# GLA keys ahead of the gate's chain, the last RG-LRU root and scan inside head 0, and the diagonal products in one lot

### What is the reference?

```python
xn = rms_norm(x, norm_mix_pre); z = xn @ w_in
# B: RG-LRU.  C: gated linear attention (GLA), 4 heads, d_k 128, d_v 256
a = exp(log_a); u = sqrt(-expm1(2.0 * log_a)) * i * xc      # the root
h = associative_scan(a1 * a2, a2 * b1 + b2)                 # the scan
y_lru = gelu(lg) * h
log_a = log_sigmoid(glr @ gate_up + b_gate) / GLA_TAU       # the gate's chain
bcum = cumsum(log_a)
q_t = qc * exp(bcum); k_t = kc * exp(-bcum); k_end = kc * exp(b_last - bcum)
o = (causal(q_t k_t^T) v) + q_t S;  S = decay * S + k_end^T v
mix = sum_b(sigmoid(gate_b) * (y_b @ w_branch[b])) @ w_out
x = x + rms_norm(mix, norm_mix_post)
hn = rms_norm(x, norm_mlp_pre)
x = x + rms_norm(square(relu(hn @ w_up)) @ w_down, norm_mlp_post)
```

### What was edited?

On ScalarE, the cast for the units up to `gq` 3 goes ahead of the last block's gate chain, the last root goes from before the GLA heads into head 0 (behind its values), and the copies of the turned queries and of the turned branch gate go behind the first softplus. On VectorE, the first RG-LRU output goes behind the last block's input and the scaled keys of head 0; in heads 1 to 3 the scaled keys go ahead of the gate's chain; in head 0 the first step of the gelu goes into the chain's wait, and the last scan goes behind the state's update. Before the MLP, both lots of diagonal products run before the first unit instead of one before each of two units, and the four splits of the sums follow one another on ScalarE and on VectorE, with the cast or the difference of a weight unit behind all four rather than between them. What is computed is the same, operation by operation.

```diff
--- before.py
+++ after.py
@@ -833,8 +833,9 @@
 
             for j in range(UPQ):
                 for i, u in enumerate(quad("up", j)):
-                    if j == 0 and i < 2:
-                        add_scaled(i)
+                    if j == 0 and i == 0:
+                        add_scaled(0)
+                        add_scaled(1)
                     if j == 0:
                         pe.wait_ge(x2t_sb, i + 1)
                     own(u, lambda k, x: X2T[:, k, x, :])
@@ -1054,16 +1055,11 @@
             lru_root(LRU_N - 2)
             gates_out(LRU_N - 1)
             scaled_out(GQN, ("gq",), gqn_sb)
+            hi_after(("gq", 3))
             gates_chain(LRU_N - 1)
-            hi_after(("gq", 3))
             hi_after(("gk", 0))
-            lru_root(LRU_N - 1)
-            act.wait_ge(trgq_pe, 1)
             for parity in range(2):
                 act.wait_ge(k_stored[parity], 8 * FOX_H)
-            act.activation(GQT, turned(zb("trgq")), ACT.Copy, scale=DH_SCALE).then_inc(gqt_sb, 1)
-            act.wait_ge(trlg_pe, 2)
-            act.copy(LGT[:, 4:8, :], turned(zb("trlg", 1))).then_inc(lgt_sb, 1)
 
             def head_norm(h):
                 act.wait_ge(gss_pe, h + 1)
@@ -1081,6 +1077,11 @@
                 st(act.activation(EA, ZG, ACT.Abs))
                 st(act.activation(EA, EA, ACT.Exp, scale=-1.0))
                 act.activation(EA, EA, ACT.Ln, bias=1.0).then_inc(gln, 1)
+                if h == 0:
+                    act.wait_ge(trgq_pe, 1)
+                    act.activation(GQT, turned(zb("trgq")), ACT.Copy, scale=DH_SCALE).then_inc(gqt_sb, 1)
+                    act.wait_ge(trlg_pe, 2)
+                    act.copy(LGT[:, 4:8, :], turned(zb("trlg", 1))).then_inc(lgt_sb, 1)
                 if h > 0:
                     head_norm(h - 1)
                 if h in (1, 2):
@@ -1110,6 +1111,8 @@
                 for t in range(2):
                     ins = act.activation(GVN[:, t, :], H2[:, t * 2 * P:(t + 1) * 2 * P], ACT.Copy, scale=RCOL[:, t:t + 1])
                 ins.then_inc(gvn_sb, 1)
+                if h == 0:
+                    lru_root(LRU_N - 1)
                 hi_after(("gv", h, 1))
                 hi_after(fill[1][-1])
                 hi_after(fill[2][-1])
@@ -1166,11 +1169,9 @@
                     ins = act.activation(X2T[:, 2 * i + t, 0, :], TRX2[i][:, t, :], ACT.Copy, scale=col(C_G2 + 2 * i + t))
                 ins.then_inc(x2h_sb, 1)
 
-            sum_high(0)
-            sum_high(1)
+            for i in range(4):
+                sum_high(i)
             hi_after(OUT[7])
-            sum_high(2)
-            sum_high(3)
             hi_after(("up", 0, 0))
             act.wait_ge(x2_done, 2)
             for c in range(2):
@@ -1496,10 +1497,7 @@
             lru_input(LRU_N - 2)
             lo_after(("gq", 1))
             lru_scan(LRU_N - 2)
-            lo_after(("gq", 2))
-            lru_input(LRU_N - 1)
             lo_after(("gq", 3))
-            lru_out(0)
 
             def gla_out(h):
 
@@ -1520,23 +1518,24 @@
                 dve.wait_ge(k_stored[parity], 8 * FOX_H)
             dve.wait_ge(v_stored, 16 * FOX_H // 2)
             dve.memset(KTT[:, 0:PLAIN], 0.0)
+            lru_input(LRU_N - 1)
+            wait_units(dve, ("gk", 0), 0)
+            normed(KG, H[0]).then_inc(kg_sb, 1)
+            lru_out(0)
             for h in range(GLA_H):
                 fill = GLA_FILL[h]
-                if h == 0:
+
+                if h > 0:
                     wait_units(dve, ("gk", h), 0)
                     normed(KG, H[0]).then_inc(kg_sb, 1)
-                    gelu_first(1)
-                    lru_scan(LRU_N - 1)
-
                 dve.wait_ge(gln, h + 1)
                 st(dve.scalar_tensor_tensor(out=EA, in0=ZG, scalar=0.0, in1=EA, op0=ALU.min, op1=ALU.subtract))
                 st(dve.tensor_tensor_scan(BC, RST[:, :], EA, 0.0, ALU.mult, ALU.add))
                 for i, last in enumerate((HIST - 1, *(HIST + b_ - 1 for _, b_ in SEGS))):
                     ins = dve.tensor_scalar(small[:, 4 + i:5 + i], BC[:, last:last + 1], 1.0 / GLA_TAU, None, ALU.mult)
                 ins.then_inc(bc_done, 1)
-                if h > 0:
-                    wait_units(dve, ("gk", h), 0)
-                    normed(KG, H[0]).then_inc(kg_sb, 1)
+                if h == 0:
+                    gelu_first(1)
                 dve.wait_ge(dec_done, h + 1)
                 dve.wait_ge(kg_sb, h + 1)
                 if h > 0:
@@ -1582,6 +1581,7 @@
                 after(2, S0[:, 1, h, :]).then_inc(gs_done, 1)
                 lo_after(fill[2][-1])
                 if h == 0:
+                    lru_scan(LRU_N - 1)
                     lru_out(1)
                 if h == GLA_H - 1:
                     merge(1, 1)
@@ -1644,11 +1644,9 @@
             dve.tensor_scalar(DIAG, ID[0:OWN, 0:OWN], r1, None, ALU.mult).then_inc(diag_done, 1)
             dve.wait_ge(mo_sq, 2)
             dve.tensor_tensor(MO[:, H1], zo("out", 1), G1[:, H1], ALU.mult).then_inc(mo_done, 1)
-            sum_low(0)
-            sum_low(1)
+            for i in range(4):
+                sum_low(i)
             lo_after(OUT[5])
-            sum_low(2)
-            sum_low(3)
             dve.wait_ge(mo_done, 2)
             for half in (H0, H1):
                 dve.scalar_tensor_tensor(out=X2[:, half], in0=MO[:, half], scalar=r1, in1=XRES[:, half], op0=ALU.mult,
```

### What does the profiler show before the change?

One profiled execution on the slowest core, in us unless ns is written; L12 is line 12 of the kernel. 1 busy time (PEld: TensorE's weight loads), 2 busy tenths in 40 slices (PEclk: granted clock), 3 DMA queues, 4 the chain that ended last, 5 costly groups with the idle time before them and its releaser, 6 DMA issues. The chain is left out here.

```text
span 522.6 us, 7158 instructions; the slowest of 8 cores (518.5 to 522.6 us)
## 1 busy us (share of the span) xinstructions
PE 502.5 (96%) x2678; PEld 386.2 (74%) x2678; DVE 399.3 (76%) x574; ACT 343.7 (66%) x484; POOL 54.1 (10%) x86
## 2 busy tenths in 40 slices
PE   5999999999999999999979999999999989999995
PEld 4676878688868886887569788797886666666663
DVE  4768997968696789676967975747567969999893
ACT  5898383765276637662998665845557769888771
POOL 2622100120012001100000100000000002231000
PEclk9999999999999999999989999999999989999999
DMA  8999897454644554157842874527259999999950
GB/s 231 334 307 343 268 293 239 129 133 143 194 132 137 143 186 133 56 156 220 241 157 64 247 233 135 191 80 201 82 168 305 317 344 342 308 332 347 335 180 25
DMA packets 30934, 109.88 MB, mean 210 GB/s; under 512 B 3856, under 2 KB 4208, under 8 KB 30644
## 3 DMA queue, kind: packets, MB, share of 16 engines
q1 hardware_dynamic: 27972, 99.66, 60.6%
q0 software_dynamic: 2928, 9.77, 6.8%
HBM read 107.03 MB, written 2.39 MB: 209 GB/s over the span
## 5 line engine op out<-in xcount | busy, mean ns | idle before, releaser
L1226 DVE TENSOR_TENSOR w_lo<-w_raw,w_hi 128x1024 fp32r<-128x1024 f32 x152 | 188.1, 1270 | 33.1 <-ACT w_hi L866 29.2
L866 ACT CAST w_hi<-w_raw 128x1024 fp32r<-128x1024 f32 x147 | 150.5, 1050 | 75.4 <-PE psum L532 43.3
L532 PE MATMUL psum<-xn_hi_lo,w_hi 128*128 128x512 f32 x320 | 102.5, 402 | 1.2 <-DVE w_lo L1226 1.2
L542 PE MATMUL psum<-w_hi,xn_hi_lo 128*128 128x256 f32 x512 | 96.1, 289 | 4.3 <-DVE arena_a L1235 3.5
L542 PEld LDWEIGHTS psum<-w_hi,xn_hi_lo 128*128 128x128 f32 x512 | 81.3, 194 | 6.9 <-DVE arena_a L1235 4.9
L542 PE MATMUL psum<-w_lo,xn_hi_lo 128*128 128x256 f32 x256 | 73.1, 286 | 0.0
L532 PEld LDWEIGHTS psum<-xn_hi_lo,w_hi 128*128 128x128 f32 x320 | 61.1, 192 | 16.1 <-issue 2.8
L518 PE MATMUL psum<-w_hi,xn_hi_lo 128*80 128x512 f32 x208 | 68.1, 409 | 0.0
L532 PE MATMUL psum<-xn_hi_lo,w_lo 128*128 128x512 f32 x160 | 63.4, 396 | 0.0
L518 PE MATMUL psum<-w_hi,mix_x_hi_lo 128*80 128x512 f32 x160 | 51.2, 401 | 2.0 <-DVE w_lo L1226 0.9
L542 PEld LDWEIGHTS psum<-w_lo,xn_hi_lo 128*128 128x128 f32 x256 | 49.8, 195 | 0.0
(11 more groups left out here) (275 smaller groups left out, 716.8 us busy)
## 6 DMA issues: line engine op xcount, KB each, us to landing
w_raw<-in_wu SPq DMA_DIRECT2D x152, 512.0 KB, 8.0
w_raw_tail<-in_wu SPq DMA_DIRECT2D x32, 512.0 KB, 16.0
arena_a<-in_ck POOLq DMA_DIRECT2D x4, 512.0 KB, 7.3
arena_a<-in_vp POOLq DMA_DIRECT2D x4, 512.0 KB, 10.8
arena_b<-in_xt SPq DMA_DIRECT2D x4, 432.0 KB, 8.8
lru_w<-in_wax POOLq DMA_DIRECT2D x8, 128.0 KB, 4.2
arena_a<-in_s POOLq DMA_DIRECT2D x1, 1024.0 KB, 8.5
out_gs_new<-arena_a POOLq DMA_DIRECT2D x1, 1024.0 KB, 11.1
```

The costliest lines, as they stand in the source:

```text
L532: mm = pe.matmul(bank, w_[w][:, k, :], XHL[:, k, x, :], start=(i == 0), stop=(i == len(passes) - 1))
L542: mm = pe.matmul(H2[:, t * 2 * P:(t + 1) * 2 * P], XHL[:, k, x, t * P:(t + 1) * P], w(u + k // 4)[:, (k % 4) * 256:(k % 4 + 1) * 256], sta ...
L866: act.copy(high(u), raw_of(u)).then_inc(w_hi, 1)
L1226: dve.tensor_tensor(low(u), raw_of(u), high(u).bitcast(F32), ALU.subtract).then_inc(w_lo, 1)
```

### What were the times without the change?

| | before |
|---|---|
| time, median of 3 runs | 527.2 us (527.08 to 527.46) |
| the profiled execution | 524.66 us |
| its spans, 8 cores | 518.5 to 522.6 us |
| slowest core (core 7), mean granted TensorE clock | 0.988 |
| mean granted clock, other cores | 0.985 to 0.997 |
| TensorE busy (core 7) | 502.5 us, 96% of the span |
| VectorE busy | 399.3 us, 76% |
| ScalarE busy | 343.7 us, 66% |
| GpSimd busy | 54.1 us, 10% |
| DMA, mean over the span | 210 GB/s, 109.88 MB |

### What happened to the run time?

Faster: a run takes 1.3% less time than it did.

The changed kernel takes 521.22 us (median of 4 runs, 520.5 to 522.25) against 527.21 us for the one before: 5.99 us less, a ratio of 0.9874 with a 95% interval of 0.9848 to 0.9900. The profiled execution took 521.74 us, with core spans of 513.4 to 519.8 us.

The account below looks back on a forecast made before the run. TensorE, busy for 96% of the span, was taken to bound the kernel. Gains of 2.4 + 1.5 - 0.5 + 0.8 + 0.8 + 0.4 + 0.5 = 5.9 us, less about 1.2 us, gave 522.5 us, range 519.8 to 525.6.

Parts of the forecast that it names:

- the wait of TensorE for head 0's scaled keys: Ahead of the first GLA head's values: TensorE's 2.65 us wait for the scaled keys shrinks, about 2.4 us gained.
- 1.5 for the clock: Right after that gap, 270 to 275 us: most of some 1.7 us lost at 1.2 GHz comes back, 1.5 us.
- new wait of 0.5 us on the turned keys: Head 0: TensorE wants the turned keys earlier than the gate's chain gives them, a loss of about 0.5 us.
- things it could not see: About 1.2 us taken off, such as for the root and its table load (1.9 us) pushing casts in head 0.
- two waits for the keys: Later heads: the keys cost TensorE 0.8 us over two waits, which the reordering removes.
- the gate's chain to have slack: Later heads: the keys may delay the chain by 1 to 2 us; ScalarE idles 6.39 us ahead of its turned-key copy.
- the wait for the first sums: Before the MLP: the second diagonal lot, 1.1 us, fills TensorE's 0.80 us wait for the first summed tiles.
- the wait for a split weight: MLP: of the 0.9 us wait about half remains, counted as 0.4 us gained.
- 0.5 of clock: Before the MLP, behind the wait for the sums: of some 1.7 us at half clock, 0.5 us counted as gained.
- The weight loads' lead: Weight loads end about 10 us ahead of their last use, so a shift of 5 us stands.
- 2.0 us of clock in these two places: Lower clock regained: 1.5 us behind the wait for head 0's scaled keys and 0.5 us before the MLP.

Follow-up runs that it names:

- the head-0 part alone: Kernel before plus only casts ahead of the last gate chain, head 0's early keys, moved copies, root and scan inside head 0; ratio 0.9969, median 523.6 us.

### Why was the prediction right?

The forecast was 522.5 us, 4.7 less than before; measured were 521.2 us, 6.0 less. Its mechanism holds: TensorE, busy for 96% of the span, gained in the few places where it had stood still or run at the lower clock. Its terms came out unequally.

**The main cause: two chains ahead of head 0, both made shorter.** TensorE needs two things there, one after the other: head 0's keys scaled by the norm, which stood behind casts, splits and the RG-LRU output, and then the keys scaled by the gate, which come from the gate's chain (softplus, scan, exponentials) and stood behind the last root and scan. The prediction put the largest gain at the wait of TensorE for head 0's scaled keys. TensorE had waited 2.65 us there, and was at the lower clock behind that wait on six of eight cores. From the last RG-LRU gate product to the first turned key it took 24.9 us before and 20.9 after, at full clock on all eight cores. That is 4.1 us of the 5.3 that all stretches behind the start give together; 0.8 of them are handed back in the rest of head 0. The prediction's 2.4 us for the wait and 1.5 for the clock name these 4 us. Before, the keys as the gate's chain scales them came only just after: on core 0, at full clock, TensorE waited another 0.2 us for these. So the early keys alone do not give the 4 us. With the last root and scan put back ahead of the gate's chain, TensorE started the values early and then stood 2.15 us at their end, waiting for the keys that the chain scales, and the stretch took 23.2 us. With head 0's keys, the RG-LRU output and the casts in the old order, and root and scan left where the change put them, it took 24.6 us. Each part alone only passes TensorE on to the other chain's end.

**The new wait of 0.5 us on the turned keys did not come.** The prediction had the gate's chain start about 2.4 us earlier, and took 0.5 us off for a wait at its end. It gave the chain nothing for the root's leaving it, and it missed that a square root between two exponentials costs ScalarE two table loads here. The kernel before shows both on core 7, the root's (L972) and that of the chain's exponential (L1082):

```profile
266.91 1.28 ACT L972 ACT_TABLE_LOAD   x1
...
270.75 1.28 ACT L1082 ACT_TABLE_LOAD   x1
```

So the root costs the chain 3.2 us: one load of 1.28 us and 0.63 us for the root, and one more of 1.28 us for the chain's exponential. With the root gone no load stands ahead of the exponential, which used the table that was still there. The chain ended 3.2 us earlier than with root and scan put back, and the keys were ready 1.0 us ahead of TensorE. The copies of the turned queries and of the branch gate, which also went behind the softplus, had taken another 0.6 us ahead of the chain (268.74 to 269.36 us on core 7 before); no run put them back alone. The Trainium skill, in "ScalarE: Activation LUTs", section "What ACT_TABLE_LOAD costs", gives about 1283 ns for such a load, which the rows here match at 1.28 us. The Trainium skill adds about 1380 ns of draining for each switch; the trace shows none here. In the kernel with the root put back, the cast ahead of the root's load ends 0.02 us before it (264.52 + 1.04 to 265.58) and the root starts 0.01 us behind it (265.58 + 1.28 to 266.87).

**The root was not free in head 0.** The prediction put it among things it could not see and took 1.2 us off for them together. It shows in the timeline of the changed kernel, core 3:

```profile
279.58 1.28 ACT L973 ACT_TABLE_LOAD   x1
...
280.87 0.63 ACT L973 ACTIVATE arena_b<-arena_b 128x512 f32<-128x512 f32 x1
...
281.41 3.87 ACT L867 CAST w_hi<-w_raw 128x1024 fp32r<-128x1024 f32 x4
...
282.47 2.36 DVE L1227 TENSOR_TENSOR w_lo<-w_raw,w_hi 128x1024 fp32r<-128x1024 f32 x2 [1.96 <-ACT w_hi L867]
...
289.71 0.40 PE L785 MATMUL psum<-arena_a 128*128 128x16 f32 x2 [0.62 <-DVE arena_a L1567]
```

The root and its table load hold up four casts, VectorE idles 1.96 us for them, its state update comes later, and TensorE waits 0.62 us for the state. The rest of head 0 took 17.4 us where it had taken 16.6. With root and scan put back it was 16.6 again, on the cores at full clock. The scan was put back with the root, but in the changed kernel it stands behind the state's update, so it can't be what holds the update up.

**Heads 1 to 3: right, and a little more.** The prediction gave 0.8 us for two waits for the keys, and held the gate's chain to have slack. Both hold: the waits went, no new one took their place, and at full clock the three heads took 94.0 us in place of 95.2. The 1.2 us exceed the 0.8 us shown as idle. With the keys of these heads put back behind the gate's chain, three such waits, 1.1 us as shown, cost 1.9 us. Our estimate from these is that such a stop cost TensorE about 0.25 us here beside what the profile shows as idle.

**Before the MLP: right in size.** Forecast were 0.8 us for the wait for the first sums, 0.4 of the wait for a split weight and 0.5 of clock, 1.7 us in all. From the first turned residual to the end it took 102.1 us in place of 104.2, and 104.2 again with the two lots put back. The wait for the sums is gone, and that for the weight fell from 0.9 or 1.0 us, on the six cores that had it, to 0.6 us. On cores at full clock the stretch took 103.4 us before and 102.1 after, 1.3 us for the two waits, where 1.2 had been forecast. The other 0.8 us are the clock: four of eight cores had taken 1.6 us more at the lower clock, where 0.5 us had been counted. The weight loads' lead held: no later wait for weights appeared in the MLP.

**The clock as a whole: less than was counted, and the waits more.** The prediction counted 2.0 us of clock in these two places. Beside the cores at full clock in the same stretch, the lower clock had cost 0.9 us a core ahead of head 0 and 0.8 us before the end, and both are gone. By the granted clock, as bracketed in the table of stretches, it is 1.3 us in each; that is more than the time it costs, as a slower core also waits less. But in heads 1 to 3 and up to the residual the changed kernel lost 1.2 us more to the lower clock than the kernel before. So the clock gave about 0.5 us net, where 2.0 had been counted. On cores at full clock the stretches behind the first gate product fell by about 4.9 us (3.2 to the first turned key, less 0.8 in the rest of head 0, 1.2 in heads 1 to 3, 1.3 behind the residual). For these the prediction had 3.9 us, and 2.7 with the 1.2 us that it took off for what it could not see. So it is in part luck that the forecast came within 1.3 us: too little for the waits and too much for the clock made up for each other.

Part of the extra loss begins behind a wait of 0.6 us for the state in head 3, which both kernels have: two of the eight cores fell to the lower clock there before and six after. From windows of core 7 of the changed kernel:

```profile
386.00:389.00 3.00, 2.36 (x19) 2.11 (x18) 2.86 (x6) 1.05 (x1) 0.37 (x1) 1.00 1.00 266
389.00:392.00 3.00, 3.00 (x11) 2.02 (x11) 0.69 (x2) 2.14 (x5) 0.19 (x1) 0.52 1.00 276
```

Why more cores fall there is open. Five kernels with parts of the change, with the same wait in head 3, show two to four such cores in their profiled executions, so at least part of it may be scatter.

**What stays unsettled.** The single parts were told apart by the stretches of one profiled execution each, not by the time: their ratios of 0.989 to 0.997 have intervals that overlap. They do rank in the order of the stretches added up, from the head-0 part alone (0.9969; 2.2 us less than before by the stretches) to the whole change (0.9874; 5.3 us less). The 2.3 us that the first 94.1 us lost in the profiled execution lie ahead of the change, and no run explains them.

### What carries over to other kernels?

When the busiest engine waits for one chain, find the chain that would end next and ask how much later: moving the keys alone gained 1.7 of 4.1 us up to the first turned key, because the gate's chain then ended last, and moving what stood ahead of the gate's chain alone gained 0.3. Here a lone square root on ScalarE cost its own table load and that of the exponential behind it, 1.28 us each; count both when you place such an operation, and put it where nobody waits for the casts or copies behind it. Where single parts of a change are smaller than the scatter of the time, compare stretches between instructions that all kernels have, core by core.

### What did the runs show of the hardware?

The lower clock (1.2 GHz) came behind a wait of 2.6 us on 10 of 16 cores (the kernel before, and the changed one with head 0's keys put back behind the RG-LRU output) and behind one of 2.15 us on 4 of 8; in the same stretch without the wait it came on none of 32. Before the MLP it came on 13 of 24 cores (three kernels) where TensorE stopped for 0.8 us behind the residual's and the first diagonal products, and on none of 32 (four kernels) where it went on. Shorter stops of 0.6 us for the state, in all seven kernels, were followed by it on 24 of 56 cores in head 3 and on 7 of 56 in head 2; the five kernels that have such a stop in head 0 too show it there on none of 40. So the same wait brings the lower clock on some cores and not on others, and more often behind one stop than behind another of the same length. Around the start of head 0 and before the MLP it made the stretch 1.1 to 1.7 us longer than on the cores at full clock, more than the wait of 0.8 us itself. On one core it was 2.7 us, with the granted clock at 0.50 for the whole of 270 to 275 us.
